# A wider halo group, a convolution on four 64x64 tiles, and another order of the first loads

## What was changed

- The halo group of the first feed-forward block is 64 columns: the 32 halo tokens and the first 16 tokens of A and of B, which VectorE copies in (`edge`). The matmuls and the element-wise work of A and B there cover the other 496 columns.
- The convolution of eight chunks instead of six is done on TensorE, two chunks at a time, by four 64x64 tiles of the array. Two of the tiles share the rows of one half of the partitions and two the other, and rows of the halves are exchanged in the output, for which the host reorders rows of three vectors and of `w_b_proj`. Eight taps at a time stand among the projections, in two PSUM banks of their own. VectorE builds the diagonals, one instruction for each chunk, and does the taps of the other eight chunks.
- At the start the load of B's x waits for the third weight tile, and the third and fourth tiles no longer wait for part of B's x. A's first three pairs are followed by B and H for each pair, and the statistics of B are 16 matmuls at the end of A's second pair.

```diff
+HE = 16
+HW = HN + 2 * HE
@@ glu_units
-    for x in xs:
-        for j in js[:lead]:
+    for j in js[:lead]:
+        yield A, j
+    for j in js[:lead]:
+        for x in xs[:0:-1]:
             yield x, j
@@ the convolution's places
-PE_CONV = (1, 3, 5, 7, 9, 10)
+CR = 64
+CB = 128 // CR
+GROUPS = (
+    ((2, 3), [("glu", 5, 0), ("glu", 5, 1), ("glu", 6, 0), ("glu", 6, 1)]),
+    ((4, 5), [("glu", 7, 0), ("glu", 7, 1), ("glu", 8, 0), ("glu", 8, 1)]),
+    ((8, 9), [("glu", 10, 0), ("glu", 10, 1), ("glu", 11, 0), ("glu", 11, 1)]),
+    ((10, 11), [("v", n, 0) for n in range(2, 6)]),
+)
+ROUNDS = 8
+CONV_BANKS = (6, 7)
+DIAG_AT = {0: (0, None), 1: (1, None), 2: (2, None), 3: (3, None), 7: (4, 0), 8: (5, 0), 9: (6, 1), 10: (7, 1)}
@@ taps_in
-        return 0 if n < 3 else 16 if n - 1 in PE_CONV else 8
+        return 0 if n < 3 or n in (12, 13) else 10 if 7 <= n < 11 else 8
     if kind == "ga":
-        return 14 if n < 5 else 0
+        return 12 if n < 5 else 0
+    if kind == "v":
+        return 3 if 2 <= n < 10 else 2 + n % 2
@@ TensorE, ffn
-                            ins = mms(ps[:, b, c * HN:(c + 1) * HN], lambda k: wt[:, k, fl * 128:(fl + 1) * 128],
+                            ins = mms(ps[:, b, c * HW:(c + 1) * HW], lambda k: wt[:, k, fl * 128:(fl + 1) * 128],
                                       lambda k: xnh[:, k, :], NDC, c == 0)
...
-                            mms(ps[:, b, :], lambda k: wt[:, k, fl * 128:(fl + 1) * 128], lambda k: xn[:, x, k, :],
+                            mms(ps[:, b, lo:], lambda k: wt[:, k, fl * 128:(fl + 1) * 128], lambda k: xn[:, x, k, lo:],
...
-                            if i == 0 and x == A and kind == "gate" and f == (4 if s == "f1" else 0):
+                            if i == 0 and x == A and s == "f2" and kind == "gate" and f == 0:
                                 stat(s, B)
+                            if i == 0 and x == A and s == "f1" and kind == "up" and f == 3:
+                                stat_x(B)
@@ TensorE, conv
-                for k in range(k0, min(k0 + 16, CW)):
-                    ins = e.matmul(ps[:, b, :], dg[p][:, j, k - k0, :], zt[p][:, zi, 2 + k:2 + k + TN],
-                                   start=(k == 0), stop=(k == CW - 1), skip_group_check=True)
+            for k in range(lo, hi):
+                for j, c in enumerate(chunks):
+                    d = PE_CONV.index(c) % NDG
+                    for i in range(CB):
+                        rows = slice(i * CR, (i + 1) * CR)
+                        ins = e.matmul(ps[j * CR:(j + 1) * CR, CONV_BANKS[i], :], dg[p][rows, d, k, :],
+                                       z_view(p, c)[rows, 2 + k:2 + k + TN], start=(k == 0), stop=(k == CW - 1),
+                                       skip_group_check=True, tile_position=(i * CR, j * CR))
@@ ScalarE, diagonals (all its calls go)
-            for k in range(k0, min(k0 + 16, CW)):
-                ins = e.activation(dg[p][:, j, k - k0, :], ident[:, :], AF.Identity, scale=dww[:, c, k:k + 1])
@@ VectorE
+        def edge(s, x):
+            e.wait_ge(xn_ok, at(xn_ok, (s, x, NDC - 1)))
+            c0 = HN + x * HE
+            e.tensor_scalar(xnh[:, :, c0:c0 + HE], xn[:, x, :, 0:HE], 1.0, None, ALU.mult).then_inc(
+                edge_ok, ev(edge_ok, (s, x)))
...
+        def diagonals(p, n, group_before):
+            c = PE_CONV[n]
+            if group_before is not None:
+                e.wait_ge(mm_ok, at(mm_ok, (p, "conv", group_before)))
+            e.tensor_tensor(dg[p][:, n % NDG, :, :],
+                            idents[:, :].rearrange("p (o n) -> p o n", o=1).to_broadcast([128, CW, CR]),
+                            dww[:, c, :].rearrange("p (k o) -> p k o", o=1).to_broadcast([128, CW, CR]),
+                            ALU.mult).then_inc(dg_ok, ev(dg_ok, (p, c)))
@@ GpSimd, in front of a weight load
-            if t == 6:
-                sums("f1", B, 0, NDC)
-            if t == 2:
-                e.wait_ge(x_ld[B][1], 16)
             if t == 4:
                 e.wait_ge(x_ld[B][3], 16)
@@ SyncE
+        e.wait_ge(w_ld[2], 16)
         for q in range(4):
             e.dma_start(out=h[:, B, 4 * q:4 * q + 4, :], in_=xTv[:, 4 * q:4 * q + 4, TN:T]).then_inc(x_ld[B][q], 16)
```

More of the change, by code:

```diff
@@ L141, in chunks_of @@
     return [(x, 2 * q + l) for x, q in units if x != H for l in range(2)]
-PE_CONV = (1, 3, 5, 7, 9, 10)
+CR = 64
[8 more added lines that the diff above has]
+CONV_BANKS = (6, 7)
+PE_CONV = tuple(c for chunks, places in GROUPS for c in chunks)
+CONV_PART = {place: (g, ROUNDS * n, min(ROUNDS * n + ROUNDS, CW))
+             for g, (chunks, places) in enumerate(GROUPS) for n, place in enumerate(places)}
+CONV_AT = {places[-1][0:2]: g for g, (chunks, places) in enumerate(GROUPS)}
+Y_ROWS = list(range(D))
+for chunks, places in GROUPS:
+    for i, c in enumerate(chunks):
+        for j, cj in enumerate(chunks):
+            for r in range(CR):
+                Y_ROWS[c * 128 + j * CR + r] = cj * 128 + i * CR + r
+DIAG_AT = {0: (0, None), 1: (1, None), 2: (2, None), 3: (3, None), 7: (4, 0), 8: (5, 0), 9: (6, 1), 10: (7, 1)}
+NDG = 4
 DVE_CONV = tuple(c for c in range(NDC) if c not in PE_CONV)
@@ L245, in build_nc @@
     Gp = [G[:, p * 8192:(p + 1) * 8192] for p in range(2)]
-    zt = [Gp[p][:, 0:2 * (HN + TN)].rearrange("p (s n) -> p s n", s=2) for p in range(2)]
-    dg = [Gp[p][:, 1088:1088 + 3 * 2048].rearrange("p (s k n) -> p s k n", s=3, n=128) for p in range(2)]
+    dg = [Gp[p][:, 0:NDG * CW * CR].rearrange("p (s k n) -> p s k n", s=NDG, n=CR) for p in range(2)]
     vhat = [Gp[p].rearrange("p (t c) -> p t c", c=D) for p in range(2)]
@@ L251, in build_nc @@
     Zp = [G[:, 8192:16896], xn[:, A, :, :].rearrange("p k n -> p (k n)")]
-    zs = [Zp[p][:, 0:10 * (HN + TN)].rearrange("p (k n) -> p k n", n=HN + TN) for p in range(2)]
+    zs = [Zp[p][:, 0:15 * (HN + TN)].rearrange("p (k n) -> p k n", n=HN + TN) for p in range(2)]
     yb = [Zp[p][:, 0:8192].rearrange("p (k n) -> p k n", n=TN) for p in range(2)]
@@ L299, in build_nc @@
     xnh_ok = sem("xnh_ok")
+    edge_ok = sem("edge_ok")
     gate_ok = sem("gate_ok")
@@ L316, in build_nc @@
     dg_ok = sem("dg_ok")
+    idents_ok = sem("idents_ok")
     tap_ok = sem("tap_ok")
@@ L403, in stat, with stat_x @@
                      skip_group_check=True).then_inc(mm_ok, ev(mm_ok, (s, "stat", x), [("sq", (s, x, NDC - 1))]))
+        def stat_x(x):
+            for dc in range(NDC):
+                e.wait_ge(sq_ok, at(sq_ok, ("f1", x, dc)))
+                ins = e.matmul(ps[:, 6 + x, :], onesD[:, :], sq[:, sqs.where.get(("f1", x, dc), 0), :], start=(dc == 0),
+                               stop=(dc == NDC - 1), skip_group_check=True)
+                ins.then_inc(mm_ok, ev(mm_ok, ("f1", "stat", x) if dc == NDC - 1 else ("f1", "part", x, dc),
+                                       [("sq", ("f1", x, dc))]))
         def stat_h(s):
@@ L415, in ffn @@
             halo = s == "f1"
+            lo = HE if halo else 0
             for i, (f0, f1) in enumerate(SLICES):
                 for n, (x, j) in enumerate(glu_units(i, halo)):
-                    tg, wg = weight((s, "g", j))
-                    tu, wu = weight((s, "u", j))
                     if x == H:
+                        tg, wg = weight((s, "g", j))
+                        tu, wu = weight((s, "u", j))
                         if i == 0 and j == 0:
                             e.wait_ge(xnh_ok, at(xnh_ok, s))
+                            e.wait_ge(edge_ok, at(edge_ok, (s, A)))
+                            e.wait_ge(edge_ok, at(edge_ok, (s, B)))
                         b = bank((s, "h", j))
                         for c, (wt, fl) in enumerate(((wg, 0), (wg, 1), (wu, 0), (wu, 1))):
-                            ins = mms(ps[:, b, c * HN:(c + 1) * HN], lambda k: wt[:, k, fl * 128:(fl + 1) * 128],
+                            ins = mms(ps[:, b, c * HW:(c + 1) * HW], lambda k: wt[:, k, fl * 128:(fl + 1) * 128],
                                       lambda k: xnh[:, k, :], NDC, c == 0)
@@ L475, in mask_sums, with conv @@
                 ins.then_inc(mm_ok, ev(mm_ok, ("cc", half)))
[L477 to L483, removed]
-                for k in range(k0, min(k0 + 16, CW)):
-                    ins = e.matmul(ps[:, b, :], dg[p][:, j, k - k0, :], zt[p][:, zi, 2 + k:2 + k + TN],
-                                   start=(k == 0), stop=(k == CW - 1), skip_group_check=True)
-                ins.then_inc(mm_ok, ev(mm_ok, (p, "conv", c, k0), [("dg", (p, c, k0)), ("zt", (p, c))]))
+        conv_held = {6: None, 7: None}
+        def conv(p, *place):
+            if place not in CONV_PART:
+                return
+            n, lo, hi = CONV_PART[place]
+            chunks = GROUPS[n][0]
+            if lo == 0:
+                e.wait_ge(z_ok, at(z_ok, (p, chunks[-1])))
+                e.wait_ge(dg_ok, at(dg_ok, (p, chunks[-1])))
+                for c, b in zip(chunks, CONV_BANKS):
```

(107 more changed lines are left out.)

52 lines of the change are left out of this document (23 added, 29 removed).

## What the kernel has to compute

```python
h = x
h = h + 0.5 * swiglu(rmsnorm(h), ffn1_gate, ffn1_up, ffn1_down)      # 2048 -> 5632 -> 2048
z = rmsnorm(h) @ w_in            # u_a | v_a | glu_a | glu_b | gate_a | gate_b, 2048 columns each
y_a = spatial_gating(u_a, v_a) @ w_a_proj                            # 128 x 128 mixing of positions
z_b = glu_a * sigmoid(glu_b)
y_b = causal_depthwise_conv(z_b, width 31) + dw_b                    # 2048 channels, in 16 chunks of 128
y_b = silu(layernorm(y_b)) @ w_b_proj
h = h + (sigmoid(gate_a) * y_a + sigmoid(gate_b) * y_b) @ w_out
h = h + 0.5 * swiglu(rmsnorm(h), ffn2_gate, ffn2_up, ffn2_down)
h = h + sigmoid(rmsnorm(h) @ w_ple_gate) * (p @ w_ple_proj)
out = rmsnorm(h)
```

## Where the time went without the edit

| | |
|---|---|
| time, median of 3 runs (lowest to highest) | 3200.06 us (3199.69 to 3200.07) |
| profiled execution: its time / span of its slowest core | 3200.72 us / 3198.8 us |
| spans of the 8 cores | 3191.7 to 3198.8 us |
| TensorE matmul busy | 3133.7 us (98%), 17008 instructions |
| VectorE / ScalarE / GpSimd busy | 1170.6 / 520.7 / 387.0 us |
| chain that ended last, TensorE's share | 95% |
| mean granted TensorE clock of the slowest core | 0.991 |

### One profiled run, no edit

The page is one execution under the profiler, slowest core; times in us unless marked ns, Lnnn a source line. Parts: engine busy times, 40 slices in busy tenths (PEclk is TensorE's granted clock), DMA queues, the critical chain, the costliest instruction groups (busy, mean ns, idle before and its releaser), DMA issues.

```text
span 3198.8 us, 42866 instructions; the slowest of 8 cores (3191.7 to 3198.8 us)
## 1 busy us (share of the span) xinstructions
PE 3133.7 (98%) x17008; PEld 1469.4 (46%) x17008; DVE 1170.6 (37%) x1722; ACT 520.7 (16%) x1075; POOL 387.0 (12%) x467
## 2 busy tenths in 40 slices
PE   4999999999999999999999999999999999999997
PEld 1444444444444444444444444444444444444445
DVE  2211211021115898852598861251111001110377
ACT  2100000000013432030442021120000000000233
POOL 2000000000013131110041110220000000000331
PEclk8999999999999999999999999999999999999999
DMA  9444444354437668878659889834444444443343
GB/s 201 80 71 75 77 69 69 64 86 73 66 75 165 111 109 148 148 145 152 122 93 161 152 157 203 154 66 79 79 79 79 69 73 83 79 79 66 67 79 106
DMA packets 57155, 328.68 MB, mean 103 GB/s; under 512 B 7936, under 2 KB 12288, under 8 KB 20992
## 3 DMA queue, kind: packets, MB, share of 16 engines
q0 software_dynamic: 40880, 291.26, 53.3%
q1 hardware_dynamic: 16080, 34.68, 3.3%
HBM read 600.38 MB, written 16.78 MB: 193 GB/s over the span
## 4 chain that ended last, share of the span: by engine, by line
PE 95%; DVE 2%; DMA 1%; SPq 1%; issue 1%; ACT 0%; POOL 0%; POOLq 0%; DVEq 0%; ACTq 0%
PE ps L394 85%; PE ps L514 7%; PE ps L485 3%; DMA h<-xT 1%; DMA ring<-f1u 1%; DVE xn L903 1%; SPq L1341 0%; DVE G L1175 0%; PE ps L560 0%; PE ps L400 0%; DVE rs L1180 0%; DVE rs L898 0%; SPq L1338 0%; DVE h L965 0%; SPq L1339 0%
## 5 line engine op out<-in xcount | busy, mean ns | idle before, releaser
L394 PE MATMUL ps<-xn,ring 128*128 128x512 bf16 (+1 forms) x8832 | 1915.7, 377 | 25.8 <-DMA ring<-f1u 25.3
L394 PEld LDWEIGHTS ps<-xn,ring 128*128 128x128 bf16 x8832 | 862.8, 98 | 1036.6 <-issue 53.3
L394 PE MATMUL ps<-G,ring 128*128 128x512 bf16 (+1 forms) x4032 | 737.5, 344 | 0.0
L394 PEld LDWEIGHTS ps<-G,ring 128*128 128x128 bf16 x4032 | 343.2, 97 | 392.9 <-issue 0.7
L919 DVE TENSOR_TENSOR G<-tmp,ps 128x512 bf16<-128x512 f32 x176 | 120.9, 687 | 1069.8 <-PE ps L394 1066.7
L693 ACT ACTIVATE tmp<-ps 128x512 f32<-128x512 f32 x176 | 105.1, 597 | 1476.8 <-PE ps L394 1476.7
L965 DVE SCALAR_TENSOR_TENSOR h<-ps,h 128x512 f32<-128x512 f32 x192 | 132.4, 690 | 458.6 <-PE ps L394 458.6
L1019 DVE SCALAR_TENSOR_TENSOR h<-xn,dww_sb,h 128x512 f32<-128x512 bf16 x300 | 225.7, 818 | 0.0
L1019 DVE SCALAR_TENSOR_TENSOR h<-G,dww_sb,h 128x512 f32<-128x512 bf16 x300 | 223.2, 810 | 0.0
L1247 POOL TENSOR_TENSOR rs<-rs,sq 128x512 f32<-128x512 f32 x119 | 143.2, 1203 | 173.3 <-ACT sq L673 168.3
L673 ACT ACTIVATE sq<-h 128x512 bf16<-128x512 f32 x143 | 87.8, 627 | 218.2 <-DVE h L965 122.4
(11 more groups left out here) (124 smaller groups left out, 1139.9 us busy)
## 6 DMA issues: line engine op xcount, KB each, us to landing
ring<-win POOLq DMA_DIRECT2D x96, 1024.0 KB, 10.8
ring<-f1g POOLq DMA_DIRECT2D x22, 1024.0 KB, 10.4
ring<-f1u POOLq DMA_DIRECT2D x22, 1024.0 KB, 13.2
ring<-f2g POOLq DMA_DIRECT2D x22, 1024.0 KB, 10.5
ring<-f2u POOLq DMA_DIRECT2D x22, 1024.0 KB, 11.9
ring<-f1d POOLq DMA_DIRECT2D x16, 1024.0 KB, 10.5
ring<-wa POOLq DMA_DIRECT2D x16, 1024.0 KB, 8.7
ring<-wb POOLq DMA_DIRECT2D x16, 1024.0 KB, 9.2
```

The costliest lines, as they stand in the source:

```text
L394: ins = e.matmul(out, lhs(k), rhs(k), start=(first and k == 0), stop=(k == nk - 1), skip_group_check=True)
```

## Expected

The prediction took TensorE to bound the kernel, busy 3133.7 of 3198.8 us; halo -20, convolution -9 and start -10 summed to -39 us, so 3161 us, range 3132 to 3188.

## On the chip

Change in run time: -1.3%.

| | before | after |
|---|---|---|
| time, median | 3200.07 us | 3158.51 us (3158.28 to 3158.70) |
| ratio, 95% interval | | 0.987 (0.9848 to 0.9893) |
| span of the slowest core | 3198.8 us | 3156.7 us |
| TensorE matmul busy | 3133.7 us | 3098.7 us |
| VectorE / ScalarE busy | 1170.6 / 520.7 us | 1128.1 / 411.3 us |

The medians, here and in the experiments, count every run; the ratios and the ranges leave out those in which one die or both ran slow (3306.43 us before and 3544.13 us after among them), which would move no median by more than 0.3 us. The kernel is 41.6 us faster, 2.5 us from the forecast and inside its range.

A forecast was written before the change was run, and what follows sets the result against it.

The forecast's parts named there:

- Halo: First feed-forward block: 4224 wide matmuls lose 16 columns, -28 us; 2112 halo matmuls grow to 64 columns, +8; net -20 us.
- The 4 ns: First feed-forward block: estimated extra time of each of 2112 halo matmuls when widened to 64 columns, +8 us in all.
- Convolution: TensorE's convolution: 82.4 us becomes 248 overlapping rounds of four, 55 us, plus switching and weight loads; net about -9 us.
- the term for weight loads: Tiled convolution on TensorE: badly hidden weight loads may add as much as the tiling switches, up to 10 us.
- leaving and entering the tiling: Tiled convolution on TensorE: 64 tiling switches, each emptying the pipeline for at most 0.16 us, up to 10 us.
- predicted no new wait: VectorE: loses 124 taps, gains 16 diagonal builds; load falls on balance, so no new wait was priced.
- Start: First projections: begin near 30 us instead of 43.05, then stop some 4 us for the third weight pair; net -10 us.
- the 4 us: Start: TensorE's stop for the third weight pair, which still waits for B's x, some 4 us.
- The strongest way to the other side: Convolution: four tiles do not overlap, costing 218 us, 136 more; kernel near 3306 us; slower by over 0.2% had 0.11.

## Afterwards

### Why the prediction was right

The forecast was 3161 us, 39 us less by three terms; the measured time is 3158.51. The prediction's ground was that TensorE bounds the kernel, so that a change is worth what it takes off TensorE's work and its idle start. That held: its busy time fell by 35.0 us, from 3133.7 to 3098.7, and the rest of the 41.6 us is idle time. That the sum came within 3 us is in part luck: the convolution gave 12 us more than forecast, the start some 6 and the halo some 3 less.

**The main cause: the convolution and the halo group, each by TensorE time.** With the convolution of before put back alone the kernel took 3179.42 us, and with the halo group put back alone 3175.71: 20.9 and 17.2 us of the 41.6. With the first loads put back alone it took 3164.87, 6.4 us. The three add up to 44.5 us; the 2.9 us too many stand against the 16 statistics matmuls of B and the other order of units, which came with the change and had no run of their own.

**Halo: predicted -20, right.** The step was that a short matmul costs far more than its columns, so that 32 more cost little. Wide matmuls fell from 220.0 to 212.9 ns, as the 16 columns say; a halo matmul rose from 28 ns for 32 columns to 32 ns for 64, and from 30 to 35 ns in the block's second product. The 4 ns that the prediction took for this had no row behind them, and they were met. That is -28 and +9 us by TensorE's busy time, and 17.2 us by the run with the halo group put back. The Trainium skill (TensorEngine Tiling, Instruction Overhead) says that a matmul of one column takes as long as one of 60, about 60 cycles; at 2.4 GHz that is 25 ns, an estimate from that figure. The trace is near it, with 28 ns at 32 columns.

**Convolution: predicted -9, measured -21; the term for weight loads was the error.** The four tiles overlap in full: 64x64 matmuls start 3 ns apart and a round of four takes 216 ns, as long as one ordinary matmul. To 55 us for the rounds the prediction added up to 10 us for leaving and entering the tiling and as much again for weight loads that hide badly (together up to 75 us, or 7 less than before; it took 9). The first was near the truth. One visit to the tiling, eight rounds or 32 matmuls, takes 1.86 us instead of 8 x 0.216 = 1.73, and sixteen ordinary matmuls in front of it take 3.55 instead of 3.46: 0.22 us for each of 32 visits, 7 us in all. That is in line with the Trainium skill (TensorEngine Tiling, Key Properties), by which a change of the mode drains the engine. The second was nothing: no round waits for its weights. So the convolution costs 59.8 instead of 82.4 us of TensorE's time.

**VectorE: predicted no new wait, right in the mixing stage.** There it lost 124 taps, gained 16 diagonal builds of 2.4 us, and TensorE waited 0.8 us for it in all. Its load rose where A's convolution begins, from 107.09 to 115.59 of 130 us, and fell behind that. TensorE's new wait for VectorE arose elsewhere, at the start.

**Start: predicted -10, worth about -4.** The step was that, with two pairs of weight tiles ahead of B's x, the projections begin near 30 us and later stop some 4 us for the third pair. (These terms alone, 13 us earlier and a stop of 4 instead of 5.3, would have made 14; the prediction took 10.) The first projections do begin at 31.5 instead of 43 us. What failed is the 4 us: B's x lands at 64 us, and the third pair is asked for only then. VectorE too must have B's x before its first product, and so leaves TensorE without a bank for 5.8 us. Behind that stand B's statistics, which the prediction did not price: they take 7.3 us instead of 1.1, as their 16 matmuls follow ScalarE's squares one by one. With VectorE's wait moved out of the way the bank wait went and the statistics ended 8 us earlier, but TensorE then stood for 8.2 us for the third pair's weights: 15.5 us lay between the end of A's second pair and its third, and the kernel took 3159.60 us, no gain. After either pause the granted clock is low: in the change it was 0.54 from 64.8 to 71.0 us, near the lower level of 1.2 GHz, where matmuls took 0.39 us each. The kernel before had the same behind its own pause of 5.7 us, with 0.60 from 65 to 72 us, so this is no new loss.

**The strongest way to the other side did not come.** It had the four tiles not overlapping, at 3306 us. Even with the same matmuls ordered one tile after another the kernel took 3240.38 us, where 32 of them took 4.53 us instead of 6.9; in the change's order they overlap wholly.

### What to carry to other kernels

Where TensorE is full, price its work by what each shape costs in the trace: columns moved from matmuls that pay by the column to short ones that hardly do save time (here 28 us against 9), and four independent 64x64 matmuls that follow each other in the queue cost one (216 ns here). Put neighbours on different tiles, and pay for each change of tiling (0.22 us a visit here) by doing many rounds at a visit. A load that is put back so that others come first hands its delay to everything that waits for it: list all of those before counting the gain.

### What the runs showed of the hardware

- Tile matmuls on four 64x64 tiles start 3 ns apart, and rounds follow at 216 ns with all four weight loads hidden. The Trainium skill (TensorE: Matmul & The Clock Gate, Measured speedup vs the span model) has about 4 ns for each tile more; the trace agrees.
- The same page of the Trainium skill (under The mechanism) says that matmuls start strictly in the order of the program. Here the times speak against it. With one tile's eight matmuls in a row, then the next tile's, a start at 895 ns follows one at 890 ns, too soon for the same tile, whose starts lie some 216 ns apart; so it is taken for the next tile's first, before the sixth to eighth of the first tile (1109, 1325 and 1540 ns). The records do not name the tile, but the sum agrees: starts in program order, a tile's own 0.216 us apart, would put the last of the 32 some 6.0 us behind the first, and the whole place took 4.53 us. The measurement decides.
- Pauses of 5.8 and 8.2 us at the start, in the change and with VectorE's wait moved, were each followed by matmuls at a lower granted clock, 0.54 and 0.64 over the next 6 us, so that the 16 that came next took 6.36 and 5.38 us, where 16 of 512 columns took 3.63 us at a granted clock of 1.00. In these rows the granted clock is the third number from the end:

```profile
64.80:71.00 6.20, 6.20 (x17) 2.25 (x18) 0.97 (x2) 0.00 (x0) 0.51 (x1) 0.54 0.75 121
```

```profile
78.20:84.00 5.80, 5.38 (x16) 1.99 (x16) 4.40 (x7) 0.01 (x1) 0.00 (x0) 0.64 0.74 144
```

The kernel before, on core 2, behind its pause of 5.7 us:

```profile
65.00:72.00 7.00, 6.91 (x20) 2.60 (x21) 0.00 (x0) 0.48 (x1) 1.08 (x1) 0.60 1.02 172
```
